# Three projections of a two-layer trunk turned from f32 products into three products of rounded halves

### What does this kernel compute?

```python
IN_SIZES = (384, 256, 32, 512, 128, 128, 1024, 1024)   # q_c kv_c k_pe q_g k_g v_g gate_mla gate_gqa
...
    q_c, kv_c, k_pe, q_g, k_g, v_g, gate_mla, gate_gqa = split_cols(h @ w_in, IN_SIZES)
    q = (rms_norm(q_c, q_norm_g) @ w_qb).reshape(b, t, MLA_HEADS, MLA_NOPE + MLA_ROPE)
...
    o_mla = o_mla.reshape(b, t_out, MLA_HEADS * MLA_V) @ w_o_mla
    o_gqa = attend(qg, kg, vg, n_ctx, latent_only, GQA_SCALE)
    o_gqa = o_gqa.reshape(b, t_out, GQA_HEADS * GQA_HEAD_DIM) @ w_o_gqa
    merged = (jax.nn.sigmoid(gate_mla[:, start:]) * o_mla
              + jax.nn.sigmoid(gate_gqa[:, start:]) * o_gqa)
    return merged @ w_out
```

### What does the change do?

The input, branch and output projections are computed from rounded halves too. The lower half of every split weight is written over the weight itself in the ring (`ring_lo`), the upper half to small buffers in the work area, which is laid out anew. The input projection's column slabs become four groups (384, 288, 256 and 512 columns); the 384- and 512-wide ones come as two slabs of half the contraction each. Its results rotate over six PSUM banks instead of three.

```diff
-IN_SLABS = [(0, 192, True), (192, 192, True), (C_KV, KVL + ROPE, False), (C_KG, 2 * HKV * HD, False),
-            (C_QG, 256, True), (C_QG + 256, 256, True)]
+IN_GROUPS = [(C_Q, QL, True, 2), (C_KV, KVL + ROPE, False, 1), (C_KG, 2 * HKV * HD, False, 1), (C_QG, HG * HD, True, 2)]
+IN_BANKS = (4, 5, 6, 0, 1, 2)
...
@@ TensorE, input projection
-                        for k in range(KD):
-                            mm = pe.matmul(ps[:, 4 + n % 3, 0:cols], hT[:, k, tk(t)], w[:, k, :],
-                                           start=(k == 0), stop=(k == KD - 1))
+                    pe.wait_ge(sem("iw_split"), before_layer("iw_split", l) + s + 1)
...
+                        for kk in range(KD // parts):
+                            k = part * KD // parts + kk
+                            if i == 0:
+                                pe.wait_ge(sem("h_split1"), before_layer("h_split1", l) + k + 1)
+                            mm = pe.matmul(out, hT_hi[:, k, tk(t)], w_hi[:, kk, :], start=(k == 0), stop=False)
...
+                            pe.matmul(out, hT_lo[:, k, tk(t)], w_hi[:, kk, :], start=False, stop=False)
+                            mm = pe.matmul(out, hT_hi[:, k, tk(t)], w_lo[:, kk, :], start=False, stop=(k == KD - 1))
...
@@ TensorE, last attention outputs: the two halves one step apart; then the branches
-                        for m, w in enumerate((wa, wb)):
-                            for k in range(4):
-                                mm = pe.matmul(ps[:, b + m, 0:nq], w[:, k, c:c + P], oT[:, 4 * m + k, q0:TOK],
-                                               start=(k == 0), stop=(k == 3))
+                        for k in range(KD):
+                            out = ps[:, b + k // 4, 0:nq]
+                            mm = pe.matmul(out, w_hi[:, k, :], oT_hi[:, k, q0:TOK], start=(k % 4 == 0), stop=False)
...
+                            pe.matmul(out, w_hi[:, k, :], oT_lo[:, k, q0:TOK], start=False, stop=False)
+                            mm = pe.matmul(out, w_lo[:, k, :], oT_hi[:, k, q0:TOK], start=False, stop=(k % 4 == 3))
...
@@ TensorE, output projection
-                            mm = pe.matmul(ps[:, 4 + n % 4, 0:256], mT[:, k, tk(t)], w[:, k, :],
-                                           start=(k == 0), stop=(k == KD - 1))
+                            mm = pe.matmul(out, mT_hi[:, k, tk(t)], w_hi[:, k, :], start=(k == 0), stop=False)
...
+                            pe.matmul(out, mT_lo[:, k, tk(t)], w_hi[:, k, :], start=False, stop=False)
+                            mm = pe.matmul(out, mT_hi[:, k, tk(t)], w_lo[:, k, :], start=False, stop=(k == KD - 1))
...
@@ ScalarE, input projection (VectorE subtracts in the same order: in_lo(0), h_lo, in_lo(1), ...)
+                in_hi(0)
+                h_hi(l, 1, range(NT))
+                in_hi(1)
...
+                    if s + 2 < len(IN_SLABS):
+                        in_hi(s + 2)
...
@@ ScalarE, merge
+                    act.wait_ge(sem("mT_sum"), before_layer("mT_sum", l) + j + 1)
+                    act.activation(mT_hi[:, j, tq[0] * P:TOK], mg_t[:, 0, 0:nq], ACT.Copy).then_inc(sem("mT_hi_ready"), 1)
+                out_hi(1)
...
@@ VectorE, merge
-                    dve.tensor_tensor(mT[:, j, tq[0] * P:TOK], mg_t[:, 0, 0:nq], mg_t[:, 1, 0:nq], ALU.add)\
+                    dve.tensor_tensor(mg_t[:, 0, 0:nq], mg_t[:, 0, 0:nq], mg_t[:, 1, 0:nq], ALU.add).then_inc(sem("mT_sum"), 1)
+                    dve.wait_ge(sem("mT_hi_ready"), before_layer("mT_hi_ready", l) + j + 1)
+                    dve.tensor_tensor(mT_lo[:, j, tq[0] * P:TOK], mg_t[:, 0, 0:nq], mT_hi[:, j, tq[0] * P:TOK], ALU.subtract)\
```

More of the change, by code:

```diff
@@ L58 @@
 C_GB = C_GA + D
-IN_SLABS = [(0, 192, True), (192, 192, True), (C_KV, KVL + ROPE, False), (C_KG, 2 * HKV * HD, False),
-            (C_QG, 256, True), (C_QG + 256, 256, True)]
-SLAB_KG = 3
+IN_GROUPS = [(C_Q, QL, True, 2), (C_KV, KVL + ROPE, False, 1), (C_KG, 2 * HKV * HD, False, 1), (C_QG, HG * HD, True, 2)]
+IN_SLABS = [(g, part) for g, (_, _, _, parts) in enumerate(IN_GROUPS) for part in range(parts)]
+G_KV, G_KG = 1, 2
+IN_BANKS = (4, 5, 6, 0, 1, 2)
 ADA_PARTS, ADA_COLS = 3, 2048
@@ L108, in in_tiles @@
 def in_tiles(l):
-    return [(s, t) for s, (_, _, q) in enumerate(IN_SLABS) for t in (tiles_q(l) if q else range(NT))]
+    return [(g, t) for g, (_, _, q, _) in enumerate(IN_GROUPS) for t in (tiles_q(l) if q else range(NT))]
 _UNITS = NT * (HM + HG)
@@ L154, in slab_list @@
     for l in range(DEPTH):
-        for s, (c, n, _) in enumerate(IN_SLABS):
-            add("in", cols(a["w_in"][l], c, n))
+        for s, (g, part) in enumerate(IN_SLABS):
+            c, n, _, parts = IN_GROUPS[g]
+            add("in", cols(a["w_in"][l], c, n)[:, part * KD // parts:(part + 1) * KD // parts, :])
             if l == 0:
@@ L196, in before_layer, with layout, placed @@
             return LAYER_COUNTS[name] if l else 0
+        S_AT = 10240
+        sizes = dict(R_mem=13312, hT_mem=KD * TOK, z_mem=NT * C_VG, q_mem=NT * HM * DK, v_mem=NT * HM * VD,
+                     k_mem=NT * HM * DK)
+        ARENA = sum(sizes.values())
+        QT, QGT, HT_HI, HT_LO, Z = 0, KD * TOK, 2 * KD * TOK, 3 * KD * TOK, 4 * KD * TOK
+        KGT = Z + NT * C_VG
+        W = KGT + HKV * TOK
+        Q_TM, K_TM, V_MEM = W, W + NT * HM * DK, W + 2 * NT * HM * DK
+        def layout(stack, tensors):
+            return [stack.enter_context(nc.sbuf_tensor(name, shape, dt)) for name, shape, dt in tensors]
+        def placed(name, at, shape):
+            with ExitStack() as stack:
+                return layout(stack, [(f"under_{name}", [P, at], F32), (name, [P, *shape], F32R)])[1] if at else \
+                    layout(stack, [(name, [P, *shape], F32R)])[0]
+        with ExitStack() as stack:
+            ring_lo = [stack.enter_context(nc.sbuf_tensor(f"ring_lo{i}", [P, SLOT], F32R)) for i in range(RING)]
         ring = [sb(f"ring{i}", [P, SLOT]) for i in range(RING)]
@@ L201, in build @@
         v_gqa = sb("v_gqa", [P, NT, HKV * HD])
[L204 to L209, removed]
         with ExitStack() as stack:
@@ L213, in build @@
         with ExitStack() as stack:
[L215 to L232, removed]
+            arena, = layout(stack, [("arena", [P, ARENA], F32)])
+        hT_hi = placed("hT_hi", HT_HI, [KD, TOK])
+        hT_lo = placed("hT_lo", HT_LO, [KD, TOK])
+        oT_hi = placed("oT_hi", QT, [KD, TOK])
+        oT_lo = placed("oT_lo", QGT, [KD, TOK])
+        mT_hi = placed("mT_hi", Z, [KD, TOK])
+        mT_lo = placed("mT_lo", KGT, [KD, TOK])
+        iw_hi = placed("iw_hi", QT, [2, SLOT])
+        wo_hi = placed("wo_hi", Z + KD * TOK, [KD, P])
+        ga_hi = placed("ga_hi", K_TM + 1024, [KD, P])
+        gb_hi = placed("gb_hi", K_TM + 2048, [KD, P])
+        ow_hi = placed("ow_hi", QGT, [2, KD, 256])
+        ffw_hi = placed("ffw_hi", QT + 2 * D, [3, KD, P])
+        dn_w_hi = placed("dn_w_hi", HT_HI, [2, D])
+        dn_g = placed("dn_g", HT_HI + 2 * D, [2, 2, TOK])
         with ExitStack() as stack:
@@ L269, in build @@
[L269 to L272, removed]
+        v_mla = view(arena, V_MEM, t=NT, c=HM * VD)
+        hT = view(arena, W + 4096, k=KD, t=TOK)
+        z = view(arena, Z, t=NT, c=C_VG)
+        xn = view(arena, Z, t=NT, c=D)
+        q_tm = view(arena, Q_TM, t=NT, c=HM * DK)
+        k_tm = view(arena, K_TM, t=NT, c=HM * DK)
+        o_tm = view(arena, W, b=2, c=2 * HM * VD)
@@ new lines, in build @@
+        probs = view(arena, W + 2048, b=2, c=TOK)
+        probsT = view(arena, W + 3072, b=2, c=TOK)
+        mg_t = view(arena, W + 3072, b=2, c=TOK)
+        sig = view(arena, V_MEM, b=4, c=TOK)
+        qT = view(arena, QT, h=HM, t=TOK)
+        kT = view(arena, Z, h=HM, t=TOK)
+        qgT = view(arena, QGT, h=HG, t=TOK)
+        kgT = view(arena, KGT, h=HKV, t=TOK)
+        cT = view(arena, 5632, j=5, t=TOK)
+        junk_act = view(arena, 5120, c=QL)
+        rope_a = view(arena, 0, c=(HG + HKV) * HD)
@@ L408, in build, with in_weights, in_used @@
         ff_slab = {n: [i for i, (name, _) in enumerate(slabs) if name == n] for n in ("w1", "w3")}
+        def in_weights(l, s):
+            i = [i for i, (name, _) in enumerate(slabs) if name == "in"][l * len(IN_SLABS) + s]
+            _, n, _, parts = IN_GROUPS[IN_SLABS[s][0]]
+            of = lambda mem: mem[:, 0:KD // parts * n].rearrange("p (k n) -> p k n", n=n)
+            return i, of(ring[i % RING]), of(iw_hi[:, s % 2, :]), of(ring_lo[i % RING])
+        def in_used(l, s):
+            g, part = IN_SLABS[s]
+            if part < IN_GROUPS[g][3] - 1:
+                return sem("iw_used"), before_layer("iw_used", l) + sum(1 for g_, p in IN_SLABS[:s + 1] if p < IN_GROUPS[g_][3] - 1)
+            return sem("in_psum"), before_layer("in_psum", l) + sum(1 for g_, _ in in_tiles(l) if g_ <= g)
         def ff_weights(n):
@@ L595, in _ @@
                 h_transpose(l, 1, range(NT))
[L598 to L604, removed]
-                        for k in range(KD):
```

(142 more changed lines are left out.)

170 lines of the change are left out of this document (79 added, 91 removed).

### What does the profiler show before the change?

One profiled execution on the slowest core, in us unless ns is written; L12 is line 12 of the kernel. 1 busy time (PEld: TensorE's weight loads), 2 busy tenths in 40 slices (PEclk: granted clock), 3 DMA queues, 4 the chain that ended last, 5 costly groups with the idle time before them and its releaser, 6 DMA issues.

```text
span 2285.8 us, 25525 instructions
## 1 busy us (share of the span) xinstructions
PE 2018.9 (88%) x10115; PEld 1293.7 (57%) x10116; DVE 728.1 (32%) x1156; ACT 563.1 (25%) x930; POOL 17.8 (1%) x24
## 2 busy tenths in 40 slices
PE   6999999996999999799998778777777877999896
PEld 4767666685777778676798412222222222665685
DVE  1037642223222223427533200000000002654685
ACT  2115331104222222314332200000000001553573
POOL 0000000000000000000000000000000000000000
PEclk8999999998999999899998899999999999999898
DMA  7740003131544532230053599999999999776693
GB/s 303 273 143 19 1 1 110 56 110 68 186 171 148 203 136 97 76 99 31 1 166 129 204 409 405 410 405 407 408 405 410 405 409 361 261 245 218 223 373 123
DMA packets 182027, 491.96 MB, mean 215 GB/s; under 512 B 8706, under 2 KB 76712, under 8 KB 175784
## 3 DMA queue, kind: packets, MB, share of 16 engines
q1 hardware_dynamic: 179888, 488.14, 57.3%
q10 hardware_dynamic: 2040, 2.41, 0.3%
HBM read 489.48 MB, written 1.05 MB: 215 GB/s over the span
## 4 chain that ended last, share of the span: by engine, by line
PE 68%; DMA 25%; DVE 3%; ACT 2%; issue 1%; SPq 0%; DVEq 0%; ACTq 0%
DMA ring<-in_moe_w 23%; PE ps L909 7%; PE ps L606 6%; PE ps L819 5%; PE ps L928 5%; PE ps L742 4%; PE ps L958 4%; PE ps L796 4%; PE ps L771 4%; PE ps L799 4%; PE ps L800 4%; PE ps L714 3%; PE ps L755 2%; PE ps L754 2%; PE ps L753 2%; PE ps L693 2%
## 5 line engine op out<-in xcount | busy, mean ns | idle before, releaser
L928 PE MATMUL ps<-ring,R_mem 128*64 128x512 f32 (+3 forms) x2048 | 355.3, 505 | 85.5 <-DMA ring<-in_moe_w 82.5
L928 PEld LDWEIGHTS ps<-ring,R_mem 128*64 128x64 f32 (+1 forms) x2048 | 111.1, 131 | 313.9 <-DMA ring<-in_moe_w 171.3
L1691 DVE TENSOR_TENSOR e_parts<-ring,e_parts 128x2048 fp32r<-128x2048 f32 x84 | 192.0, 2291 | 90.8 <-ACT e_parts L1253 90.5
L969 PE MATMUL ps<-ring 128*64 128x512 f32 (+1 forms) x896 | 178.1, 551 | 45.2 <-DMA ring<-in_moe_w 40.0
L1253 ACT ACTIVATE e_parts<-ring 128x2048 fp32r<-128x2048 f32 x84 | 160.5, 1916 | 131.1 <-PE ps L928 53.7
L1709 DVE TENSOR_TENSOR R_mem<-R_mem,ps 128x512 f32<-128x512 f32 (+2 forms) x28 | 16.4, 586 | 536.2 <-PE ps L928 536.2
L909 PE MATMUL ps<-e_parts,he_parts 128*128 128x512 f32 x672 | 167.2, 404 | 15.2 <-DVE e_parts L1691 15.2
L909 PEld LDWEIGHTS ps<-e_parts,he_parts 128*128 128x128 f32 x672 | 126.9, 193 | 51.0 <-DVE e_parts L1691 17.6
L796 PE MATMUL ps<-hT_hi,w_parts 128*128 128x512 f32 x352 | 139.9, 397 | 9.3 <-DMA ring<-in_dense_w 5.7
L969 PEld LDWEIGHTS ps<-ring 128*64 128x64 f32 (+1 forms) x896 | 47.4, 129 | 168.5 <-issue 88.0
L799 PE MATMUL ps<-hT_lo,w_parts 128*128 128x512 f32 x352 | 138.4, 393 | 0.0
(11 more groups left out here) (254 smaller groups left out, 2458.6 us busy)
## 6 DMA issues: line engine op xcount, KB each, us to landing
ring<-in_moe_w SPq DMA_DIRECT2D x336, 1024.0 KB, 13.2
ring<-in_w_ada SPq DMA_DIRECT2D x48, 1024.0 KB, 7.1
ring<-in_dense_w SPq DMA_DIRECT2D x33, 1024.0 KB, 10.3
ring<-in_w_in SPq DMA_DIRECT2D x22, 1024.0 KB, 7.4
ring<-in_w_out SPq DMA_DIRECT2D x8, 1024.0 KB, 6.8
ring<-in_w_o_mla SPq DMA_DIRECT2D x8, 512.0 KB, 3.6
ring<-in_w_o_gqa SPq DMA_DIRECT2D x8, 512.0 KB, 4.7
ring<-in_w_in SPq DMA_DIRECT2D x4, 768.0 KB, 8.0
```

Of the source, the lines that this page charges most:

```text
L928: mm = pe.matmul(ps[v.width * c:v.width * c + v.width, v.up_t[m] + half, at:at + wide], hTe[:, k, v.at:v.at + v.width], w[:, kk * cols + c ...
L969: mm = pe.matmul(ps[v.width * cc:v.width * cc + v.width, v.y_t_bank, 0:n], gT_t(i)[:, v.width * c:v.width * c + v.width], w[:, at + cc * n ...
L1691: dve.tensor_tensor(e_parts[:, j % 3, 1, :], ring[x_slot(j)][:, 0:2048], e_parts[:, j % 3, 0, :], ALU.subtract).then_inc(sem("x_lo"), 1)
```

### How long did it take before?

| what | before |
|---|---|
| median of 3 runs | 2284.94 us |
| profiled execution | 2287.59 us, span 2285.8 us, mean granted clock 0.968 |
| TensorE matmul busy | 2018.9 us (88%) |
| VectorE busy / ScalarE busy | 728.1 us (32%) / 563.1 us (25%) |
| TensorE busy, 42 to 110 us and 110 to 160 us | 67.14 us and 46.93 us |
| TensorE busy, 160 to 310 us (attention, layer 0) | 144.38 us |
| TensorE busy, 310 to 459 us (branches and gates, layer 0) | 148.47 us |
| split of 128x1024 f32 on VectorE (L1571), mean | 1.225 us |
| split of 128x2048 f32, ScalarE (L1253) / VectorE (L1691), mean | 1.916 us / 2.291 us |

### What was predicted before the run?

TensorE was taken to bound the kernel up to the expert stage. Products 64.6 us shorter, less some 19 us of new waits, left 46 us: 2239 us predicted, range 2225 to 2256 us.

### Did it help?

New time over old: 0.9899, so faster.

The changed kernel takes 2261.05 us, median of four runs (2259.28 to 2266.16), against 2285.61 us for the kernel before beside it: a ratio of 0.9899, 95% interval 0.9879 to 0.9919. It is faster by 24.6 us, about 1%.

The account below looks back on a forecast made before the run.

Parts of the forecast that it names:

- the sum: Projections on TensorE: f32 products of 306.8 us become 242.2 us of rounded products, counted by start spacing.
- 64.6 us off the products: Input, branch and output projections: TensorE time falls from 306.8 to 242.2 us.
- 19 us of new waits: Input starts, attention outputs, merged blocks and weight buffers: new waits together take some 19 us of the saving.
- The input and output terms: Input projections fall from 133.1 to 106.5 us, output projections from 83.2 to 69.1 us.
- The branch term: Branch projections: 90.5 us of f32 products become 66.6 us, 192 products at each gate width.
- the case against the forecast: 20 slabs: splits delay evacuations, TensorE waits 3.5 us each, its clock falls; ends near 2292 us; slower had chance 0.04.
- about 5 us a layer: Start of each input projection: TensorE waits for the first slab's split and the activations' first lower half.
- The expert stage was taken to start earlier: Expert stage starts when TensorE comes to it, so time saved in the projections should reach the end.
- The start of the input projections: Wait for first split and first lower half of activations, about 5 us a layer.
- the turned outputs and the last merged block: Last turned attention output and last merged block: two more operations each, 1 to 1.5 us apiece, in both layers.
- the 3 us put for small waits: Around the alternating weight buffers: small waits of 3 us added to the forecast.
- the largest forecast term: Input projections: from 133.1 us in f32 to 106.5 us as rounded products.

### Why the prediction missed: right in its cause, nearly twice too large in its gain

The main cause of the outcome is the one forecast: input, branch and output projections are bound by TensorE, and three products of rounded halves take less of it than one f32 product. An f32 product of 256 columns took 433 ns; three rounded ones start 120 ns apart and take 360 ns. The output projections, where nothing else changed, show it purest: 55.0 and 27.9 us became 45.8 and 23.2 us, 13.9 us less where the sum said 14.1. All projection stages together gave 45.3 us, the kernel 24.6 us (2285.61 to 2261.05 us). The Trainium skill, page "FP8 and Floating Point Precision", section "TensorE Precision Notes", has a true FP32 product make 4 passes through the array; the traces come near it, with 858 ns against 227 ns at 512 columns (3.8 times) and 433 ns against 120 ns at 256 (3.6 times). At both widths a rounded product takes some 12 ns more than a quarter of the f32 one.

Forecast was 46 us: 64.6 us off the products and 19 us of new waits. By the profiled executions, 21.4 us apart, these steps failed:

- **The products were to save 64.6 us; with the waits and the lower clock of the input stages taken out they save 56.2 us.** (45.3 us measured, plus 4.9 us of waits and an estimated 6.0 us of clock inside the input stages.) The input and output terms were close (24.5 and 13.9 us for 26.6 and 14.1). The branch term was too large, 23.9 us for 17.8. It set the group's busy time of before, which holds the tails of matmuls that run into the next group and a start at half clock, against a bare count of starts at full clock. Taken from the stages, 144.8 and 76.3 us less the gate products (384 at 227 ns, 384 at 120 ns), the f32 branches took 87.8 us and not 90.5; the new ones take 70.0 us and not 66.6. Both hold a start at half clock. At full clock an f32 product took 0.86 us at 512 columns and 0.43 us at 256, which is about 82.5 us for 64 of each, so like against like the branches save some 16 us.

- **The clock was not in the sum.** It stood in the prediction only in the case against the forecast. TensorE now waits 4.5 us for the first split at the start of each input projection, and 3.5 us for a slab in layer 0. These waits had been forecast, as about 5 us a layer; what they added was 3.7 and 4.1 us. But behind them the granted clock was 0.50 (1.2 GHz), and products of 384 columns started 0.32 us apart instead of 0.17. Over the two stages the granted clock fell from 1.00 to 0.96 and 0.95, which is 0.04 x 89.3 + 0.05 x 47.9 = 6.0 us, an estimate from the rounded clocks. With products that nobody reads put into these waits, the clock was 1.00, products of the first tile started 0.17 us apart where their data stood ready, the two stages were 4.9 us shorter and the kernel took 2256.5 us. So 4.9 us of the estimated 6.0 came back. That excludes the rival, that splits on ScalarE and VectorE slow the products beside them: they still ran. The Trainium skill, page "TensorE: Matmul & The Clock Gate", section "What's actually happening", calls the throttled clock the default state, which activity releases; the trace agrees with its 0.50 after the wait and 0.99 once the products had run.

- **The expert stage was taken to start earlier and be otherwise the same; it lost 8.1 us** (6.9 us in a second profile of the same kernel). The start held, 29.5 us earlier to the seventh expert. There VectorE stood still between two neighbouring instructions for 4.4 us, and for 2.7 us more than before at the next entry into this branch, 7.0 us in all; TensorE, waiting for VectorE's split weights, waited 7.1 us longer. The change had put 64 VectorE instructions ahead of that loop. The kernel before, with 64 more VectorE instructions (memsets of a spare tile) ahead of the loop, got the same waits (20.1 us for 13.3) and took 2293.3 us against 2285.8; the changed kernel with 64 more lost them (13.3 us again). Where the loop's code lies decides this, not the new work area or the new products. That the wait is for the fetch of the code is the likely reading. Two packets of 8192 bytes on one of the queues that carry instructions (q14) begin inside VectorE's wait at the eighth expert, and one inside the long wait at the seventh. All five profiles with the long waits have such packets inside both of them; the three profiles without them have none in VectorE's idle time before its start at the eighth expert. What is not shown is whose instructions such a packet carries. The Trainium skill, page "Runtime: NRT & Kernel Launch", section "Instruction fetch mechanics", has instructions fetched ahead in blocks, and a taken branch outside the blocks held stop the engine until its block is there. That the waits come with a branch to another variant, come at a shift of 64 instructions and are gone at 128 agrees with it; but at the seventh expert the long wait lies behind the first two VectorE instructions of the variant and not in front of them.

- **The waits, 19 us in the forecast, were 17.3 us**: 7.8 us ahead of the first input products, 4.9 us within the input stages, 4.6 us at the turned attention outputs. This step held in its sum, in part by luck. The start of the input projections had been put at 10 us, and the turned outputs and the last merged block together at about 6. The wait at the merged block did not come (no idle time before the output products), and the 3 us put for small waits were 4.9. The largest single one of these, 3.5 us at a slab of layer 0 whose load landed so late that TensorE had to wait out both splits, was not named.

Together: 45.6 - 8.4 (products) - 6.0 (clock) - 8.1 (expert stage) + 1.7 (waits) = 24.8 us. A further 3.4 us lie elsewhere, which gives the 21.4 us. Of them 2.3 us are in the dense feed-forward; a second profile of the unaltered kernel had that stage at 280.5 us, as before (280.6), so these are the run's own. With TensorE kept busy in the waits and VectorE's code moved, the changed kernel took 2250.3 us against 2262.0 us, both on one chip: the loss by the clock and the loss in the expert stage are real, separate and can be had back.

The input projections carried the largest forecast term and kept the least of it. Put back to f32 alone they cost the changed kernel only 7 to 9 us, where the sum had about 15 (26.6 us less some 11 us of waits).

### What carries over to other kernels?

When products get cheaper but need a prepared operand, write the wait for the first operand into the sum and then the clock behind it: here 4.5 us of waiting cost 2 us more at half clock, and useless products in the wait gave that back. Take what a stage costs from where its first instruction and that of the next stage start, not from a group's busy time, which counts overlaps that a count of starts doesn't. In a kernel with a runtime loop and branches, look at "issue" gaps of every engine after any change in the number of instructions ahead of it; here 64 filler instructions moved such gaps by 7 us, one way or the other.

### What did the runs show that was not expected?

- 64 instructions more on VectorE, somewhere ahead of a branching loop, cost 5.0 us there in one kernel (1006.7 to 1011.7 us from the first expert product to the end) and saved 8.4 us in the other (1014.8 to 1006.4 us; a second profile of that kernel had 1013.6 us). TensorE's idle time there moved by 7.7 us up and 7.4 us down.
- The first 57 of the one-column memsets ran in 1.64 us on VectorE, but in a place where they waited for a load they held up the first norm, and the first input product came 1.1 and 1.3 us later in the two kernels; in idle time behind the second slab's split they cost nothing that shows.
- After TensorE's idle 4.5 us at the start of the layer 0 input projection, the granted clock was back at full only 4.5 us after the products had begun (45.95 to 50.5 us).
